# The second expert pass of a two-layer block: the second layer's gate products moved from slots 114 to 165 to slots 24 to 78

## The diff under test

The gates take the slots behind the norm, the queries come behind them, and the first context tile's norm no longer runs beside the gates. In pass 1:

| work | slots before | slots after |
|---|---|---|
| norm of the latents | 78 to 88 | 11 to 24 |
| gate products | 114 to 165 | 24 to 78 |
| queries and rotations | 88 to 114 | 78 to 108 |
| update and norm of the first context tile | 140 to 165 | 130 to 154 |
| keys and values | 165 to 253 | 154 to 252 |

The ring's order follows (gates ahead of queries), the gates go to PSUM banks 2 and 3 and into three staging buffers in `spare` instead of four in `att`, and the RoPE load moves from slot 88 to slot 84.

```diff
-STAGED = 4
+STAGED = 3
...
              spread(1, (TOK_TICKS + UPDATE_TICKS, 10))
-             + spread(78, (NORM_TICKS, 10), (LAT_Q_TICKS, 26), (GATE_TICKS, 26), (GATE_TICKS, 25), (LAT_KV_TICKS, 88)),
+             + spread(11, (NORM_TICKS, 13), (GATE_TICKS, 54)) + spread(78, (LAT_Q_TICKS, 30))
+             + spread(130, (UPDATE_TICKS + NORM_TICKS, 24), (LAT_KV_TICKS, 98)),
...
+    GATES_AT.append(run(GATE_PAIRS, "raw"))
     QKV_AT.append(run(RUN_PAIRS[LAT_1], "raw", again=first))
-    GATES_AT.append(run(GATE_PAIRS, "raw"))
...
-        staged = units(L_STAGED, STAGED)
+        staged = kept(1280, STAGED)
...
             def lat_queries():
 
                 pe.wait_ge(sides_found, 16)
+                pe.wait_ge(gate_ready, GATES_1)
...
+                yield from lat_gates()
                 yield from lat_queries()
-                yield from lat_gates(0, GATES_1 // 2)
-                yield from together(lat_gates(GATES_1 // 2, GATES_1), first_tile_norm())
+                yield from first_tile_norm()
                 yield from lat_keys()
...
                     if c == 0 and n == 4:
-                        act.wait_ge(keys_done, 16)
+                        act.wait_ge(tok_done, 8)
...
-                    if r == 1 and n == 88:
+                    if r == 1 and n == 84:
                         pool.wait_ge(keys_done, 16)
                         pool.dma_start(rope_l[1], rope_in).then_inc(rope_in_sem, 16)
...
             def copy_narrow():
+                for stored in gate_stored:
+                    dve.wait_ge(stored, 16 * (GATES_1 // STAGED))
```

More of the change, by code:

```diff
@@ L100 @@
 LAT_Q_TICKS = FIRST_KEY + 2
-GATE_TICKS = GATES_1 // 2 + 2
+GATE_TICKS = GATES_1 + 2
 LAT_KV_TICKS = NU - FIRST_KEY + 10
-assert UPDATE_TICKS + NORM_TICKS == GATE_TICKS
 ATTENTION_TICKS = 2 * len(CTX_STEPS) + 5
@@ L146 @@
 CTX_SIDES = [(0, 2), (0, 3)] + [(1, g) for g in range(4)]
[L149 to L154, removed]
 def ran_out(work):
@@ L308, in build @@
         F_PQ, C_ODD, C_RSTD = C_QY, FREE + 10000, FREE + 11024
-        L_V, L_H1, L_FEAT, L_STAGED = FREE, FREE + 2320, FREE + 4368, FREE + 9744
+        L_V, L_H1, L_FEAT = FREE, FREE + 2320, FREE + 4368
         h1_0, m0, ys0 = split_at(0, "h10", DC, T), split_at(8192, "m0", DC, N_LAT), split_at(15872, "ys0", 12, N_LAT)
@@ L829, in lat_unit @@
                 for c in range(DC):
-                    if i == 0:
-                        pe.wait_ge(h_ready, 4 * DC + c + 1)
                     last = mm(ps[:, 2 + i % 2, 0:N_LAT], raw_slot(p0, i * DC + c), h1_plain[:, c, :],
@@ L852, in lat_queries, with lat_gates @@
                     yield
-            def lat_gates(start, end):
-                for g in range(start, end):
+            def lat_gates():
+                for g in range(GATES_1):
                     if g % 2 == 0:
@@ L861, in lat_gates @@
                     for c in range(DC):
-                        last = mm(ps[:, 6 + g % 2, 0:N_LAT], raw_slot(GATES_AT[0], g * DC + c), h1_plain[:, c, :],
+                        if g == 0:
+                            pe.wait_ge(h_ready, 4 * DC + c + 1)
+                        last = mm(ps[:, 2 + g % 2, 0:N_LAT], raw_slot(GATES_AT[0], g * DC + c), h1_plain[:, c, :],
                                   start=(c == 0), stop=(c == DC - 1))
@@ L879, in lat_keys @@
                 turn = len([k for k in ROPED if k < FIRST_KEY])
-                pe.wait_ge(gate_ready, GATES_1)
                 for i in range(FIRST_KEY, NU):
@@ L1643, in lat_queries, with lat_gates @@
                     yield
-            def lat_gates(start, end):
-                for k in range(start, end + 2):
-                    if k - 2 >= start:
+            def lat_gates():
+                for k in range(GATES_1 + 2):
+                    if k >= 2:
                         act.wait_ge(gate_ready, k - 1)
@@ L1650, in lat_gates @@
                             .then_inc(gate_stored[(k - 2) % STAGED], 16)
-                    if start <= k - 1 < end:
+                    if 1 <= k <= GATES_1:
                         act.wait_ge(gate_done, k)
@@ L1654, in lat_gates @@
                             act.wait_ge(gate_stored[(k - 1) % STAGED], 16 * ((k - 1) // STAGED))
-                        nc.scalar.activation(staged[:, (k - 1) % STAGED, :], ps[:, 6 + (k - 1) % 2, 0:N_LAT], ACT.Tanh, scale=0.5)\
+                        nc.scalar.activation(staged[:, (k - 1) % STAGED, :], ps[:, 2 + (k - 1) % 2, 0:N_LAT], ACT.Tanh, scale=0.5)\
                             .then_inc(gate_ready, 1)
@@ L2827, in behind_ctx @@
                 yield from norm_plain(4, gains[1][0], 0)
+                yield from idle(GATE_TICKS)
                 yield from lat_queries()
-                yield from idle(GATE_TICKS)
                 yield from update(1, 0)
```

## The program it belongs to

```python
for l in range(2):
    h = rms_norm(x, g1) * (1 + sc1) + sh1
    p = h @ w_in[l]           # q, k, v of three mixers, gates ga, gb, gc
    m = sigmoid(ga) * (ya @ wa) + sigmoid(gb) * (yb @ wb) + sigmoid(gc) * (yc @ wc)
    x = x + gt1 * (m @ wo)
    h2 = rms_norm(x, g2) * (1 + sc2) + sh2
    ...                       # top 16 of 128 x 128 keys for each head: e, g
    act = gelu(einsum('thkd,td->thk', u[e], h2))
    x = x + gt2 * einsum('thkd,thk->td', v[e], g * act)
```

## The kernel as it stood

| | us |
|---|---|
| median of 3 runs | 2933.59 |
| lowest and highest | 2931.07, 2942.56 |
| the profiled execution | 2942.47 |
| its span in the profile | 2940.5 |

### One profiled run, no edit

One profiled execution on the slowest core, in us unless ns is written; L12 is line 12 of the kernel. 1 busy time (PEld: TensorE's weight loads), 2 busy tenths in 40 slices (PEclk: granted clock), 3 DMA queues, 4 the chain that ended last, 5 costly groups with the idle time before them and its releaser, 6 DMA issues.

```text
span 2940.5 us, 32878 instructions
## 1 busy us (share of the span) xinstructions
PE 2309.6 (79%) x11156; PEld 1330.8 (45%) x11156; DVE 1776.3 (60%) x4461; ACT 1181.6 (40%) x3400; POOL 872.7 (30%) x794
## 2 busy tenths in 40 slices
PE   6998998959779998965669988887999855655655
PEld 3786798625325654621116555423678511111111
DVE  3326554785876555469876555543665777776554
ACT  4215643334763234344343334333533434333333
POOL 0000000323343333344443333342001444444442
PEclk8999999979878999988789999998999977687777
DMA  7645553999999999999999999996424999999996
GB/s 281 215 171 186 194 177 139 396 371 404 389 361 409 416 421 392 420 404 422 421 417 417 420 405 422 421 422 270 172 72 177 412 421 422 421 418 417 421 422 282
DMA packets 145383, 1017.59 MB, mean 346 GB/s; under 512 B 16064, under 2 KB 21312, under 8 KB 22720
## 3 DMA queue, kind: packets, MB, share of 16 engines
q0 software_dynamic: 112032, 810.08, 67.0%
q1 hardware_dynamic: 29440, 199.59, 17.7%
q10 hardware_dynamic: 3744, 5.83, 0.5%
HBM read 1011.25 MB, written 4.19 MB: 345 GB/s over the span
## 4 chain that ended last, share of the span: by engine, by line
PE 50%; DMA 27%; DVE 12%; ACT 6%; issue 2%; POOL 2%; POOLq 0%; ACTq 0%; SPq 0%; DVEq 0%
DMA att<-experts_in,att 24%; PE ps L1401 15%; DVE att L2760 5%; PE ps L1251 4%; PE ps L679 3%; PE ps L680 3%; PE ps L681 3%; POOL att L2080 2%; DMA ring<-stream_in 2%; PE ps L832 2%; PE ps L1300 2%; PE ps L862 2%; PE ps L1313 2%; PE ps L974 1%; PE ps L1098 1%
## 5 line engine op out<-in xcount | busy, mean ns | idle before, releaser
L1401 PE MATMUL ps<-att 128*64 128x512 f32 x3072 | 953.8, 753 | 547.9 <-ACT att L1870 547.4
L2080 POOL DMA_INDIRECT att<-experts_in,att x768 | 859.8, 1119 | 1639.8 <-PE ps L1401 1133.6
L2760 DVE CUSTOM_DVE_ANT_0 att<-att 128x1024 f32<-128x1024 f32 x768 | 929.2, 1224 | 537.9 <-DMA att<-experts_in,att 533.9
L1401 PEld LDWEIGHTS ps<-att 128*64 128x64 f32 x3072 | 219.4, 159 | 1145.0 <-ACT att L1870 794.3
L1863 ACT ACTIVATE att<-att 128x1 f32<-128x1 f32 x768 | 153.8, 200 | 865.6 <-DVE att L2760 863.6
L1870 ACT ACTIVATE att<-const,att 128x64 f32<-128x64 f32 x768 | 267.1, 348 | 73.1 <-ACT att L1865 3.0
L1865 ACT ACTIVATE att<-att 128x1 f32<-128x1 f32 x768 | 226.2, 294 | 25.0
L2133 DVE TENSOR_TENSOR ring_lo<-ring,wt_hi 128x2048 fp32r<-128x2048 f32 x41 | 94.0, 2292 | 174.5 <-ACT wt_hi L1515 174.5
L1515 ACT ACTIVATE wt_hi<-ring 128x2048 fp32r<-128x2048 f32 x41 | 78.3, 1911 | 160.4 <-DMA ring<-stream_in 100.5
L679 PE MATMUL ps<-h,wt_hi 128*128 128x256 f32 (+1 forms) x360 | 114.4, 318 | 14.2 <-DVE ring_lo L2133 7.6
L681 PE MATMUL ps<-h,ring_lo 128*128 128x256 f32 (+1 forms) x360 | 112.4, 312 | 0.0
(11 more groups left out here) (298 smaller groups left out, 3375.2 us busy)
## 6 DMA issues: line engine op xcount, KB each, us to landing
ring<-stream_in SPq DMA_DIRECT2D x159, 1024.0 KB, 8.9
att<-stream_in SPq DMA_DIRECT2D x24, 1024.0 KB, 6.4
att<-experts_in,att POOLq DMA_INDIRECT x768, 12.3
att<-bias_in POOLq DMA_DIRECT2D x16, 256.0 KB, 3.0
spare<-stream_in SPq DMA_DIRECT2D x3, 1024.0 KB, 6.9
gate_store<-att ACTq DMA_DIRECT2D x24, 128.0 KB, 7.9
x<-x_in ACTq DMA_DIRECT2D x1, 2048.0 KB, 8.1
att<-gate_store SPq DMA_DIRECT2D x1, 2048.0 KB, 11.7
```

Of the source, the lines that this page charges most:

```text
L1401: last = mm(ps[HALF * s:HALF * (s + 1), d, :], diag[:, (m + s) % DIAGS, :], rows[:, (m + s) % SLOTS, D + 512 * d:D + 512 * (d + 1)], start ...
L2080: nc.gpsimd.indirect_dma_start(out=rows[:, m % SLOTS, :], out_offset=None, in_=experts_in, in_offset=bass.IndirectOffsetOnAxis(ap=index[:, ...
L2760: v.tensor_tensor_reduce(out=u_row, in0=u_row, in1=dup[:, n // HK, n % 2, :], scale=1.0, scalar=0.0, op0=ALU.mult, op1=ALU.add, accum_out= ...
```

## A guess before measuring

DMA engines, full at about 421 GB/s, were taken to bound pass 1. Update -3.0, norm and queries apart -1.6, norm +3.0 and RoPE wait +4.7 summed to +3.1 us, so 2936.7 us, range 2928 to 2947.

## Measured

Run time stayed within half a per cent, up by 0.24%.

| | median us | runs |
|---|---|---|
| before | 2933.64 (2928.65 to 2942.56) | 20 |
| after | 2939.86 (2932.01 to 2948.79) | 20 |

The change is slower by a factor of 1.0024 (95% interval 1.0015 to 1.0033), some 6 us. That is small, but clear of noise, and the median lies in the forecast range of 2928 to 2947. The forecast was +3.1 us.

The account below looks back on a forecast made before the run.

Parts of the forecast that it names:

- The bound: Pass 1: DMA engines full at about 421 GB/s; the change moves bytes and removes none, so its best case is 4.6 us.
- The RoPE table: Ahead of slot 80's dot: DVE waits 11.8 us for the table loaded behind slot 84's gather, +4.7 us.
- The clock: PE behind the RoPE wait: slow products after idling would add 3.0 us and make the sum +6.1; left out.
- the upper end: RoPE wait: the next pair and first query also at the slow clock, 1.7 and 1.3 us more, 7.7 in all.
- The norm: Slots 11 to 24: 7.7 us of norm work and waits make busy DVE late, +3.0 us (0 to 7.7).
- The row of 10.08 us: Profile row before the change: DVE waits 10.08 us for transposes, 3.0 us of DMA time lost; used as a price.
- The update: Update without the gate product ahead on PE: 4.8 us of the transpose wait go, 5.3 stay, -3.0 us.
- Norm and queries apart: Norm gone from slots 78 to 88, ahead of the queries: the loss at 1535 to 1570 goes, -1.6 us, at worst 0.
- Gates, stores, key products at 0: Gates in slots 24 to 78: PE has room, three staging buffers do, later keys only thin out; 0 us.
- The slower rival: Slots 24 to 76: key products wait behind gates, DVE loses 21.9 us; +29.7 in all, 2963 us; chance 0.04.
- The sum: Whole change: -3.0 - 1.6 + 3.0 + 4.7 = +3.1 us, median 2936.7; with its neighbourhood (-1 to +8 us) 0.58.
- the upper ends that were named: The norm in slots 11 to 24 and the RoPE wait at full cost: 7.7 us each.

## Afterwards

### Why the prediction was right, and where not

The sign and the places of the new losses were right, and so was the cause of the larger one. The size was half of what came, +3.1 us against +6.2, and the median lies in the range because the range was 19 us wide, three times the change.

- **The bound.** Right. Pass 1 moves the same bytes at 421 GB/s, and every difference of the study is one of dips. That excluded a gain over 4.6 us, and no kernel here beat the one before beyond its spread.
- **The RoPE table.** Right in kind: 11.0 us of waiting against 11.8, a dip right behind it. Taken away, it gave back 4.5 us of the median and 4.0 of the pass. The term was too small, +4.7 against 6.4 to 6.7 in the windows. It was priced by one row, 10.08 us of waiting that lost 3.0. In the second profile of the same kernel the same kind of wait lost 1.7, so the row was no firm price. What the term left out is that the second pair behind the restart stood until 1570.12 behind a query unit and a rotation. How much of the missing 2 us is this, no run tells.
- **The clock.** The Trainium skill (TensorE: Matmul & The Clock Gate, Part 1) states that an idle array falls to half its clock. The trace agrees with it: 3.68 us against 1.94 behind 8.78 us of idle time, at a granted clock of 0.50. I left it out of the sum since the row that I priced by held a slow pair and a slow gate. The slow pair and query cost 1.7 and some 0.3 us on PE here, where the upper end had 3.0. Whether they are the 2 us that are missing is not shown.
- **The norm.** The size was off, +3.0 against 4.8 to 5.4, and so was the reason. I added up DVE's work over 45 us and took the search beside it for the cause. With that search gone, 4.0 of 5.0 us stayed. The row of 10.08 us was the wrong price here: the norm's largest lag, 10.5 us, lost 5.5, and one of 10.4 us at the update before lost 2.7 to 3.0. A difference that the traces show is that no ring load was under way at the norm, while one was issued at 1717.41, in the dip at the update. No run tested it. DVE reached slot 16 already 5.1 us late. The norm's ticks, 3.0 us of them a wait for PE that was not there at slot 83, added most of the rest, and the search of slots 17 to 24 less (8.5 us without it, 10.2 with it).
- **The update.** The wait fell from 10.1 to 3.0 us (5.3 forecast), the dip from 3.0 or 1.7 to 1.0 or 0. So the term of -3.0 came out as -2.0 and -1.7.
- **Norm and queries apart.** -1.6 forecast; with the norm alone moved, the dip fell from 1.6 or 3.0 to 0.2 us, so -1.4 or -2.8. Right.
- **Gates, stores, key products at 0.** Right: 422 GB/s from 1390 to 1560, and DVE's longest wait for key products was 1.4 us. DVE was busy 100 of the 170 us, 59% where I had reckoned 75 to 85%. The slower rival did not come.
- **The sum.** The dips give 5.3 + 6.5 + 0.5 (means of two profiles) less 4.6 (before), +7.7 us. The pass gives +7.2, the medians +6.2 and +6.7. The forecast was +3.1: the two new terms together were 4 us too small, both towards the upper ends that were named.

### What to carry to other kernels

Where transfers bound a stretch, cost a move by what starves them: how late the engine that frees the buffers is when the work begins, and how late it gets. Both work and waits add to that lag, and only idle time takes it back. Neither the free time added up over the stretch nor the longest single piece gave the price here. When a table's load is moved in one engine's stream, count its place against the place of the wait in the other's: six slots made 4.5 us of the median and 4.0 of the pass. Don't take a price from one profile: single dips of one kernel moved by up to 1.7 us. And where executions differ by 11 us, find a stretch of the trace that contains the change and repeats within 1 or 2.

### What the runs showed of the hardware

- A small load can land late. The RoPE table, 256 KB, landed 11.1 us after its issue in the kernel before and in the change, where little else but rows was under way. Issued at slot 78, while ring loads for the gates ran, it took longer, from its source line in that kernel:

```profile
DMA to landing us min/median/max: 19.2/19.2/19.2
```

In all three kernels it landed 0.7 us behind the gather that POOL had issued just ahead of it (that gather, a little over 1 MB, took 12.3, 11.5 and 19.5 us). So in these runs its time was that of the gathers ahead of it.

- The spread between executions of one kernel sits for the most part in stretches of its own: pass 0 took 766.0 to 776.1 us and the attention of the second layer 241.7 to 252.7 us with the same code, while pass 2 stayed within 640.8 and 642.2.
